# Top-k attention loop: selection rounds moved into the loop, exponentials placed ahead of copies, values and outputs one unit later

### Which function is being tuned?

```python
def dsa_attention(...):          # for each block of 128 queries
    dots = einsum('bqhe,bke->bqhk', qib, k_idx)
    score = einsum('bqh,bqhk->bqk', wb, relu(dots))
    score = where(mask, score, -inf)
    vals, idx = lax.top_k(score, topk)          # topk = 128
    kg, vg = gather(k, idx), gather(v, idx)
    s = einsum('bqhd,bqkhd->bhqk', qb, kg)
    p = softmax(where(valid, s, -inf))
    out = einsum('bhqk,bqkhd->bqhd', p, vg)
```

### Which lines change?

Four things change, all of them for the top-k attention alone (`dsa`). Three rounds of the selection for n = 3, made by VectorE between the copies of the last values and the loop, move into the loop: one round is now made in each of the units 0 to 11, where it was one in each from unit 2 on. ScalarE makes `exp(u + 2)` ahead of `ptc(u)`, where it came behind it. TensorE makes `values(u - 2)` in unit u instead of `values(u - 1)`, with four buffers for the copied transposes instead of two. The division of four finished units and the split of their outputs come one unit later.

```diff
--- before.py
+++ after.py
@@ -1155,7 +1155,8 @@
                                 v = v2[:, J, (2 * g + cc) * HD:(2 * g + cc + 1) * HD]
                             else:
                                 dst, v = bank[6 + g % 2][:, n * P:(n + 1) * P], v2[:, J, g * P:(g + 1) * P]
-                            last = mm(dst, v, free_x2[:, 8 + 2 * (u % 2) + cc, J * P:(J + 1) * P], J == 0, J == n)
+                            row = 8 + 2 * (u % 4) + cc if dsa else 8 + 2 * (u % 2)
+                            last = mm(dst, v, free_x2[:, row, J * P:(J + 1) * P], J == 0, J == n)
                     last.then_inc(use(name, "_pv")[0], 1)
 
 
@@ -1183,12 +1184,14 @@
                     transposes(u)
                     if dsa and u % NT == 3:
                         spread_sums(u // NT)
-                    if u >= 1:
-                        values(u - 1)
+                    lag = 2 if dsa else 1
+                    if u >= lag:
+                        values(u - lag)
                     if not dsa and u == 20:
                         gn_stat("sua", 0)
                         gn_stat("sua", 1)
-                values(len(units) - 1)
+                for u in range(len(units) - lag, len(units)):
+                    values(u)
 
             def first_pair(t):
                 if t == 2:
@@ -1741,10 +1744,10 @@
                 def ptc(u):
                     w = (units[u][1] + 1) * P
                     act.wait_ge(*use(name, "_t", u + 1))
-                    if u >= 2:
-                        act.wait_ge(*use(name, "_pv", u - 1))
+                    if u >= (4 if dsa else 2):
+                        act.wait_ge(*use(name, "_pv", u - 3 if dsa else u - 1))
                     if dsa:
-                        last = a(free_x2[:, 8 + 2 * (u % 2):10 + 2 * (u % 2), 0:w], psum[:, 4:6, 0:w], ACT.Copy)
+                        last = a(free_x2[:, 8 + 2 * (u % 4):10 + 2 * (u % 4), 0:w], psum[:, 4:6, 0:w], ACT.Copy)
                     else:
                         last = a(free_x2[:, 8 + 2 * (u % 2), 0:w], bank[4 + u % 2][:, 0:w], ACT.Copy)
                     last.then_inc(use(name, "_ptc")[0], 1)
@@ -1771,10 +1774,13 @@
                     v_last()
                 exp(1)
                 for u, (g, n) in enumerate(units):
-                    ptc(u)
+                    if not dsa:
+                        ptc(u)
                     if u + 2 < len(units):
                         exp(u + 2)
-                    if u % NT == 1 and u > NT:
+                    if dsa:
+                        ptc(u)
+                    if u % NT == (2 if dsa else 1) and u > NT:
                         out_tile(u // NT - 1)
                     if dsa and u % NT == 3:
                         act.wait_ge(sem("a3_spread"), u // NT + 1)
@@ -2487,11 +2493,11 @@
                         recips(u // NT)
                     if u + 2 < len(units):
                         smax(u + 2)
-                    if dsa and u % NT == 0 and u:
+                    if dsa and u % NT == 1 and u > NT:
                         divide(u // NT - 1)
                     if between:
                         between(u)
-                    if dsa and u % NT == 1 and u > NT:
+                    if dsa and u % NT == 2 and u > NT:
                         out_tile(u // NT - 1)
                 if dsa:
                     divide(len(units) // NT - 1)
@@ -2656,14 +2662,13 @@
             for t in range(2):
                 last = ts(v2[:, t, 3 * BC:4 * BC], two(c + 11, 0)[:, t * BC:(t + 1) * BC], rstd_tok[:, t:t + 1], None, ALU.mult)
             last.then_inc(sem("v_half3"), 1)
-            take(3, 3)
 
             def top(u):
 
                 if u == 1:
                     dve.wait_ge(sem("kmask_done"), 2)
                     first_lo(1)
-                if u >= 2:
+                if u < 12:
                     take(3, 1)
                 if u == 11:
                     take(3, 16)
```

### What did one profiled run look like?

One profiled execution on the slowest core, in us unless ns is written; L12 is line 12 of the kernel. 1 busy time (PEld: TensorE's weight loads), 2 busy tenths in 40 slices (PEclk: granted clock), 3 DMA queues, 4 the chain that ended last, 5 costly groups with the idle time before them and its releaser, 6 DMA issues.

```text
span 2306.5 us, 28640 instructions
## 1 busy us (share of the span) xinstructions
PE 2258.8 (98%) x11710; PEld 1835.9 (80%) x11717; DVE 1244.4 (54%) x1508; ACT 780.5 (34%) x1027; POOL 155.5 (7%) x109
## 2 busy tenths in 40 slices
PE   7999999999999999999988999999999999999999
PEld 6888888878888888887875888888877768888888
DVE  5434446597644345575567554354568864543443
ACT  4212234335422322353147322122334573221221
POOL 2000001030100100020000100000101201000000
PEclk9999999999999999999999999999999999999999
DMA  5233223220232232232320222322233101323222
GB/s 167 91 97 104 91 82 93 93 77 20 86 106 91 91 108 90 77 108 92 110 57 18 73 91 91 110 91 91 81 110 87 61 19 60 105 91 106 95 91 74
DMA packets 193443, 200.58 MB, mean 87 GB/s; under 512 B 6274, under 2 KB 188640, under 8 KB 193346
## 3 DMA queue, kind: packets, MB, share of 16 engines
q1 hardware_dynamic: 193346, 199.22, 27.4%
HBM read 191.93 MB, written 2.10 MB: 84 GB/s over the span
## 4 chain that ended last, share of the span: by engine, by line
PE 90%; DVE 7%; ACT 2%; issue 1%; DMA 1%; SPq 0%; DVEq 0%; ACTq 0%
PE psum L641 88%; DVE sm L2439 1%; DVE free_x L2549 1%; DVE w_lo L265 1%; ACT free_h L1443 1%; DVE sm L2547 1%; DVE free_x L1932 1%; PE psum L1132 0%; DVE free_h L1935 0%; DMA w_raw<-in_ffn_w_gate 0%; DVE rstd L1950 0%; ACT w_hi L257 0%; DMA arena<-in_x 0%; DVE sm L2271 0%; PE psum L783 0%
## 5 line engine op out<-in xcount | busy, mean ns | idle before, releaser
L641 PE MATMUL psum<-xg_lo,w_hi 128*128 128x512 f32 x1552 | 601.7, 390 | 0.4 <-ACT free_x L1443 0.4
L641 PE MATMUL psum<-xg_hi,w_hi 128*128 128x512 f32 x1504 | 589.7, 392 | 6.5 <-DVE xg_lo L1935 2.6
L641 PE MATMUL psum<-xg_hi,w_lo 128*128 128x512 f32 x1504 | 586.2, 390 | 0.0
L257 ACT ACTIVATE w_hi<-w_raw 128x2048 fp32r<-128x2048 f32 x180 | 342.5, 1903 | 487.8 <-PE psum L641 479.3
L265 DVE TENSOR_TENSOR w_lo<-w_raw,w_hi 128x2048 fp32r<-128x2048 f32 x178 | 409.3, 2300 | 168.1 <-ACT w_hi L257 164.8
L641 PE MATMUL psum<-h_hi,w_hi 128*128 128x512 f32 x1144 | 451.8, 395 | 0.3 <-DVE h_lo L1932 0.3
L641 PE MATMUL psum<-h_hi,w_lo 128*128 128x512 f32 x1144 | 445.7, 390 | 0.0
L641 PE MATMUL psum<-h_lo,w_hi 128*128 128x512 f32 x1144 | 445.5, 389 | 0.0
L641 PEld LDWEIGHTS psum<-xg_lo,w_hi 128*128 128x128 f32 x1552 | 291.5, 188 | 62.2 <-ACT free_x L1443 1.4
L641 PEld LDWEIGHTS psum<-xg_hi,w_hi 128*128 128x128 f32 x1504 | 282.9, 188 | 70.9 <-issue 7.0
L641 PEld LDWEIGHTS psum<-xg_hi,w_lo 128*128 128x128 f32 x1504 | 282.9, 188 | 59.1
(11 more groups left out here) (309 smaller groups left out, 2166.0 us busy)
## 6 DMA issues: line engine op xcount, KB each, us to landing
w_raw<-in_mlp_w SPq DMA_DIRECT2D x64, 1024.0 KB, 5.4
w_raw<-in_ffn_w_gate SPq DMA_DIRECT2D x22, 1024.0 KB, 5.3
w_raw<-in_ffn_w_up SPq DMA_DIRECT2D x22, 1024.0 KB, 5.3
w_raw<-in_ffn_w_down SPq DMA_DIRECT2D x16, 1024.0 KB, 5.1
w_raw<-in_diff_w_in SPq DMA_DIRECT2D x12, 1024.0 KB, 5.2
w_raw<-in_w_in SPq DMA_DIRECT2D x9, 1024.0 KB, 5.2
w_raw<-in_dsa_w_in SPq DMA_DIRECT2D x9, 1024.0 KB, 5.1
w_raw<-in_ffn_w_down SPq DMA_DIRECT2D x8, 768.0 KB, 4.4
```

Source lines behind the costliest of these rows:

```text
L257: e.activation(w_hi[:, c % 2, 0:n], w_raw[:, c % 2, 0:n], ACT.Copy).then_inc(sem("hi_done"), 1)
L641: return pe.matmul(out, lhsT, rhs, start=start, stop=stop)
```

### How fast was the old version?

| | |
|---|---|
| time before, median of 3 runs | 2309.42 us (2309.34 to 2309.56) |
| the profiled execution | 2308.26 us, span 2306.5 us |
| PE (TensorE matmuls) busy | 2258.8 us, 98% |
| DVE (VectorE) busy | 1244.4 us, 54% |
| ACT (ScalarE) busy | 780.5 us, 34% |
| granted clock of TensorE, mean | 0.997 of full speed |

### What did the forecast say?

VectorE at the entry, later TensorE, bound the kernel. Gains of 4.5 us against 4.0 us for ScalarE's order gave -0.5 us, put at a 1.2 us gain as VectorE's waits may shrink: 2308.2 us, range 2303.8 to 2311.8.

### Faster or slower?

The edit hardly moved the run time (+0.35%).

The kernel after takes 2317.1 us (median of 7 runs, 2316.48 to 2318.46), the kernel before 2309.34 us beside it: a ratio of 1.0035, 95% interval 1.0025 to 1.0045. It is slower by 7.8 us.

The account below looks back on a forecast made before the run.

Parts of the forecast that it names:

- VectorE's waits: Top-k attention loop: VectorE's waits may shrink more, so the gain is put at 1.2 us instead of 0.5 us.
- The entry: Entry to the loop: 3.3 us back from the three moved rounds, 0.6 us more from matmuls at the lower clock.
- The rounds in the loop: Units of the loop: the three moved rounds come back there, but VectorE waits elsewhere anyway; no cost in the sum.
- the chain: Steady units of n = 3: maximum, two exponentials, copy, transposes, 4.1 us, plus 3.5 us TensorE; 3.8 us a unit.
- The outputs one unit later: Loop: splitting the outputs later spares VectorE a wait, an estimated 0.6 us gained.
- The order on ScalarE: Loop: copy behind exponentials delays transposes; +1.6 us over n=3, +1.1 n=2, +0.7 n=1, +0.6 end, +4.0 together.
- The way to the other side: Units holding a round: VectorE's late maxima lengthen the chain, about 2313 us; chance of over 0.2% slower 0.08.

### Why was the prediction wrong?

The prediction had the mechanism of the loss and of the main gain, and mis-sized the loss: it put 4.0 us for ScalarE's new order against a gain of 4.5 us, added 0.7 us for VectorE's waits, and forecast 2308.2 us, no change over 0.2%. Measured: 2317.1 us, 7.8 us slower.

The main cause: ScalarE makes the exponentials of unit u + 2 ahead of the copy of unit u's transposes, and takes its work in order, so the copy waits for a maximum that is not ready. The two PSUM banks of the transposes are used by every unit, so the next transposes wait for the copy. In the kernel after TensorE's transposes wait 14.4 us for ScalarE. With this order alone undone the kernel took 2306.36 us, 2.9 us less than before; with this order alone put into the kernel before it took 2324.84 us, 15.6 us more.

Point by point (the loop is the stretch from TensorE's scores of unit 1 to the output projection, 78.82 us before and 88.84 us after; a time from one unit to another runs between the starts of their transposes):

- The entry. Predicted: 3.3 us for VectorE's three rounds that stood ahead of the maximum of unit 1, and 0.6 us for the lower clock behind TensorE's gap. Right, and rather more (but for a name: the scores behind the gap are those of unit 3, not of unit 2): with the rounds moved and nothing else, the transposes of unit 1 followed those of unit 0 after 1.39 instead of 5.20 us, 3.8 us, and 4.5 us were gained up to unit 2, at a granted clock of 1.00 instead of 0.86 over the first 12 us. That kernel took 2305.12 us, 4.1 us less than before.
- The rounds in the loop. Predicted free, since VectorE waits there anyway. Not with the old order: units 2 to 8 took 16.87 us with the rounds moved, 15.44 before, 1.4 us more. With the new order a round stands in the chain (one maximum started 1.1 us late behind it), and leaving all twelve out shortened the loop by 2.7 us.
- The outputs one unit later. Predicted: 0.6 us gained. Not seen: with the rounds moved, the loop was 75.89 us without the longer lag and the later outputs and 76.72 us with them; by the times the two can't be told apart (ratios 0.9984 and 0.9986 to the kernel before). The further 0.7 us for VectorE's waits, for which the prediction gave no row, was not seen either: all of the change but the order shortened the loop by 2.1 us.
- The order on ScalarE. This is the step that failed, by its size: 4.0 us predicted, 12.1 us measured (the loop of the kernel after 88.84 us, with the copies put ahead of the exponentials again 76.72 us). At n = 3 the chain was right: 4.1 us from the scores to the transposes predicted, 4.19 measured; a pair of units took 7.88 us where 7.6 was predicted, and 6.8 before where the prediction took 2 x 3.5. From unit 16 on the order cost 3.7 us (24.03 + 6.91 against 20.15 + 7.07), predicted 2.2. Most of what was missed there is at the end: the last exponentials held up the transposes of unit 22 by 2.06 us, for which the prediction had an estimate of 0.6. At n = 2 the order cost 2.9 us, predicted 1.1. At n = 1 it cost 4.0 us, predicted 0.7, a figure for which the prediction worked out no chain: even without a single round the transposes came 2.89 us apart with the new order, against 2.61 us (18.30 / 7) with copies first and all rounds made. And at the entry, which the sum did not hold, the order took back 1.6 us (2.96 against 1.40 us from unit 0 to 1).
- The way to the other side. The prediction named late maxima that lengthen the chain wherever a unit holds a round, ending at 2313 us. That happens, but it is the smaller part: without any round the loop was 2.7 us shorter, and still 9.4 us longer than with copies first and all rounds.

The three parts add up over the loop: rounds moved -2.9 us, lag and later outputs +0.8 us, order +12.1 us, together +10.0 us. The times give +7.8 us with an interval of about 5.8 to 10.4 us (0.25 to 0.45% of 2309.34).

What stays open: how much the longer lag of the values is worth under the new order. The loop is 95.26 us with the order alone and 88.84 us with the whole change. The moved rounds account for about 2.9 us of that, and a lower clock for some (a granted clock of 0.95 over the loop with the order alone, 1.00 after); the lag was not run alone.

### What carries over to other kernels?

When two instructions of one in-order engine change places, write down what each waits for and who waits for it: an instruction put ahead of a ready one passes its own wait on. If the one behind frees the only PSUM buffer of the next step, the waits close into a loop; its length, divided by the units that it spans, is the pace, and has to be worked out for every size of unit, not for one. Here the last stage's buffer is single, so the evacuation goes first.

### What did the runs show of the hardware?

In the kernel before, a gap of 3.04 us on TensorE at the entry to the loop was followed by a lower granted clock (0.86 on average over 12 us; the first group of four matmuls behind the gap took 1.23 us, a group of the same shape elsewhere in the loop 0.70 us). The shorter gaps of the kernel after, up to 2.06 us in one piece and 14.4 us in all, left the granted clock of its loop at 1.00. The length of a single gap does not tell the two cases apart: with ScalarE's new order alone put into the kernel before, the clock also fell behind a gap of 1.67 us in the middle of the loop, to 0.60 on average over 4.31 us.
